# A hybrid encoder layer: mixing's norm as one product and a scaling on ScalarE, list values copied by ScalarE, first gate products with a wait per slice

**Profiler page.** The page is one execution under the profiler, slowest core; times in us unless marked ns, Lnnn a source line. Parts: engine busy times, 40 slices in busy tenths (PEclk is TensorE's granted clock), DMA queues, the critical chain, the costliest instruction groups (busy, mean ns, idle before and its releaser), DMA issues. The chain is left out here.

```text
span 1327.8 us, 21723 instructions
## 1 busy us (share of the span) xinstructions
PE 1174.8 (88%) x7322; PEld 1056.7 (80%) x7322; DVE 925.2 (70%) x1538; ACT 687.6 (52%) x1191; POOL 374.7 (28%) x437
## 2 busy tenths in 40 slices
PE   4999987898999999968999942999999999999960
PEld 4999986687888888856888732999999999999960
DVE  7755532588878777756666785777777777777738
ACT  4222222466667666653232231766676666677636
POOL 1322210265520000001231214234334434334317
PEclk9999998899999999988999975999999999999995
DMA  8244455932321011029645543788888998888738
GB/s 297 89 167 166 144 190 185 319 107 92 97 59 49 8 32 33 13 64 285 196 151 187 177 177 120 249 275 280 271 261 284 272 278 276 279 269 265 214 84 338
DMA packets 161219, 242.24 MB, mean 182 GB/s; under 512 B 13232, under 2 KB 123408, under 8 KB 161168
## 3 DMA queue, kind: packets, MB, share of 16 engines
q1 hardware_dynamic: 151312, 206.97, 47.2%
q0 software_dynamic: 9856, 34.61, 9.8%
HBM read 179.37 MB, written 62.18 MB: 182 GB/s over the span
## 5 line engine op out<-in xcount | busy, mean ns | idle before, releaser
L2178 PE MATMUL ps_gate_up<-xT_hi_lo,w_hi 128*128 128x384 f32 x896 | 262.9, 357 | 1.4 <-DVE xT_hi_lo L2107 1.4
L2179 PE MATMUL ps_gate_up<-xT_hi_lo,w_lo 128*128 128x192 f32 x896 | 225.2, 251 | 0.0
L2102 DVE TENSOR_TENSOR w_lo<-w_raw,w_hi 128x2048 fp32r<-128x2048 f32 x93 | 212.3, 2283 | 0.0
L2042 ACT ACTIVATE w_hi<-w_raw 128x2048 fp32r<-128x2048 f32 x92 | 175.6, 1909 | 0.0
L2179 PEld LDWEIGHTS ps_gate_up<-xT_hi_lo,w_lo 128*128 128x128 f32 x896 | 171.6, 192 | 0.6
L2178 PEld LDWEIGHTS ps_gate_up<-xT_hi_lo,w_hi 128*128 128x128 f32 x896 | 169.6, 189 | 2.4 <-issue 1.7
L979 DVE TENSOR_REDUCE neg_max<-ps_scores 128x1 f32<-128x1024 f32 (+1 forms) x80 | 97.7, 1221 | 42.1 <-PE ps_scores L76 41.7
L873 ACT ACTIVATE pT_hi<-ps_probsT 128x512 fp32r<-128x512 f32 x160 | 87.0, 596 | 72.6 <-PE ps_probsT L1107 72.2
L1959 POOL TENSOR_TENSOR d_wait_carrier<-d_zero 128x1 f32<-128x1 f32 x78 | 36.8, 471 | 275.0 <-PE ps_xT L2168 144.9
L991 DVE TENSOR_TENSOR pT_lo<-ps_probsT,pT_hi 128x512 fp32r<-128x512 f32 x160 | 101.4, 674 | 3.8 <-ACT pT_hi L873 3.8
L882 ACT ACTIVATE probs<-ps_scores,neg_max 128x1024 f32<-128x1024 f32 (+1 forms) x96 | 93.6, 980 | 14.6 <-DVE neg_max L979 14.4
(11 more groups left out here) (278 smaller groups left out, 3137.7 us busy)
## 6 DMA issues: line engine op xcount, KB each, us to landing
w_raw<-in_w_gate SPq DMA_DIRECT2D x32, 1024.0 KB, 7.0
w_raw<-in_w_up SPq DMA_DIRECT2D x32, 1024.0 KB, 8.4
w_raw<-in_w_down SPq DMA_DIRECT2D x32, 1024.0 KB, 6.4
scratch_x<-x SPq DMA_DIRECT2D x24, 512.0 KB, 2.7
scratch_v<-v_out SPq DMA_DIRECT2D x12, 512.0 KB, 5.2
v_hi_lo<-scratch_v SPq DMA_DIRECT2D x8, 768.0 KB, 5.3
x_again<-scratch_x SPq DMA_DIRECT2D x12, 512.0 KB, 4.4
scratch_acc<-acc_out SPq DMA_DIRECT2D x12, 512.0 KB, 3.4
```

The source lines that it names most:

```text
L2042: act.activation(w_hi[c][:, :], raw[:, c, :], ACT.Copy).then_inc(hi_done, 1)
L2102: nc.vector.tensor_tensor(w_lo[c][:, :], raw[:, c, :], f32(w_hi[c][:, :]), ALU.subtract).then_inc(lo_done, 1)
L2178: nc.tensor.matmul(ps[:, 0:2 * N], w_hi[chunk][:, at], xT[:, k, :], start=k == 0, stop=False)
L2179: nc.tensor.matmul(ps[:, 0:N], w_lo[chunk][:, at], xT[:, k, 0:N], start=False, stop=False)
```

**Old kernel.**

| what | value |
|---|---|
| median of 3 runs | 1328.25 us (1327.41 to 1329.02) |
| profiled execution, its own time | 1329.58 us |
| its span | 1327.8 us |
| TensorE busy | 1174.8 us, 88% |
| VectorE busy | 925.2 us, 70% |
| ScalarE busy | 687.6 us, 52% |
| GpSimd busy | 374.7 us, 28% |
| 660 to 695 us (mixing, middle): TensorE / VectorE / ScalarE busy | 35.00 / 21.58 / 9.33 us, clock 1.00 |
| 765 to 793 us (mixing, end): the same | 14.96 / 23.32 / 7.07 us, clock 0.76 |
| 793 to 809 us (top-k alone): the same | 0.02 / 15.39 / 6.24 us, clock 0.50 |
| 825 to 860 us (first expert): the same | 35.00 / 24.46 / 22.39 us, clock 0.96 |

**Reference program.**

```python
mix = jnp.einsum('bsm,md->bsd', jnp.concatenate([pool_out, attn_out], axis=-1), w_o)
x = _layer_norm(DEEPNORM_ALPHA * x + mix, ln1_g, ln1_b)          # (x - mu) * rstd * g + b
x = _layer_norm(DEEPNORM_ALPHA * x + _expert_choice_ffn(x, ...), ln2_g, ln2_b)

def _expert_choice_ffn(x, w_router, w_gate, w_up, w_down):
    aff = jax.nn.softmax(jnp.einsum('td,de->te', xt, w_router), axis=-1)
    gate, idx = lax.top_k(aff.T, cap)
    xe = xt[idx]
    h = jax.nn.silu(jnp.einsum('ecd,edf->ecf', xe, w_gate)) * jnp.einsum('ecd,edf->ecf', xe, w_up)
    ye = jnp.einsum('ecf,efd->ecd', h, w_down) * gate[..., None]
    out = jnp.zeros((t, d), x.dtype).at[idx.reshape(-1)].add(ye.reshape(-1, d))
```

**Patch.** The norm's first pass becomes (x - mean) * gain, which doesn't read the reciprocal deviation; ScalarE multiplies by it in the next step, and GpSimd adds the bias as before. The last tile's scaling and bias are one pass of VectorE. Two of the splits of expert weights on ScalarE move ahead of the end of the pipeline, into step 12. The four copies of the values into the lists go to ScalarE. In the experts' stage the wait for all four pairs of slices of the turned rows becomes one wait per slice in the first gate group.

```diff
@@ ScalarE, step of mixing
+                if has(s, 1) and not (isinstance(s, int) and s == N_TILES):
+                    act.wait_ge(rstd_done, s)
+                    act.wait_ge(centred, s)
+                    act.activation(x1[:, 1 - slot, :], x1[:, 1 - slot, :], ACT.Copy, scale=rstd[:, 1 - slot:2 - slot]).then_inc(scaled, 1)
                 if has(s, 2):
                     act.wait_ge(logits_done, s - 1)
                     act.activation(logitsT[:, :], ps_r[:, 0:P], ACT.Copy).then_inc(logits_copied, 1)
+                if isinstance(s, int) and s == N_TILES:
+                    for c in range(2):
+                        split_expert(c)
...
             steps(act, step)
-            act.wait_ge(wo_done, N_TILES)
-            for c in range(experts.EARLY):
-                act.wait_ge(experts.loaded[c], 16)
-                act.activation(experts.hi[c][:, :], experts.raw[:, c, :], ACT.Copy).then_inc(experts.hi_done, 1)
+            for c in range(2, experts.EARLY):
+                split_expert(c)
+            act.wait_ge(topk_step, TOPK_STEPS - 4 - 1)
+            for part in range(4):
+                act.activation(list_row(1, part), found_in(value, part), ACT.Copy).then_inc(values_listed, 1)
@@ VectorE, step of mixing
-                    dve.wait_ge(rstd_done, s + 1)
-                    nc.vector.tensor_scalar(x1[:, slot, :], x1[:, slot, :], moments[:, slot, 0:1], rstd[:, slot:slot + 1],
-                                            ALU.subtract, ALU.mult).then_inc(centred, 1)
-                    dve.wait_ge(centred, s + 1)
-                    nc.vector.tensor_tensor(x1[:, slot, :], x1[:, slot, :], ln_g[:, :], ALU.mult).then_inc(scaled, 1)
+                    dve.wait_ge(stats_done, s + 1)
+                    nc.vector.scalar_tensor_tensor(out=x1[:, slot, :], in0=x1[:, slot, :], scalar=moments[:, slot, 0:1], in1=ln_g[:, :],
+                                                   op0=ALU.subtract, op1=ALU.mult).then_inc(centred, 1)
                     if isinstance(s, int) and s == N_TILES - 1:
                         dve.wait_ge(x1_done, s)
-                        dve.wait_ge(scaled, s + 1)
-                        nc.vector.tensor_tensor(x1[:, slot, :], x1[:, slot, :], ln_b[:, :], ALU.add).then_inc(x1_done, 1)
+                        dve.wait_ge(rstd_done, s + 1)
+                        dve.wait_ge(centred, s + 1)
+                        nc.vector.scalar_tensor_tensor(out=x1[:, slot, :], in0=x1[:, slot, :], scalar=rstd[:, slot:slot + 1], in1=ln_b[:, :],
+                                                       op0=ALU.mult, op1=ALU.add).then_inc(x1_done, 1)
@@ VectorE, lists: the four index rows stay, the four value rows go
-            for x, source in enumerate((index, value)):
-                for part in range(4):
...
+            for part, first_token in enumerate((0, HALF_SAMPLE, S_SAMPLE, S_SAMPLE + HALF_PROMPT)):
+                to, got = list_row(0, part), found_in(index, part)
...
@@ TensorE
             pe.wait_ge(topk_step, TOPK_STEPS)
+            pe.wait_ge(values_listed, 4)
...
-            def gate_or_up(ps, chunk, f, done):
+            def gate_or_up(ps, chunk, f, done, e=None):
 
                 for k in range(KD):
+                    if e is not None and k < 4:
+                        pe.wait_ge(x_lo_done, 4 * e + k + 1)
...
             def gate_up(e):
-                pe.wait_ge(x_lo_done, 4 * e + 4)
                 for f in range(FT):
...
-                    gate_or_up(ps_g, GATE[f // 2], f, g_done)
+                    gate_or_up(ps_g, GATE[f // 2], f, g_done, e if f == 0 else None)
```

More of the change, by code:

```diff
@@ L1277, in phase_mix @@
         topk_step, lists_turned, lists_copied = m.sem("c_topk_step"), m.sem("c_lists_turned"), m.sem("c_lists_copied")
+        values_listed = m.sem("c_values_listed")
         merge_step, half_known = m.sem("c_merge_step"), m.sem("c_half_known")
@@ L1287, in phase_mix, with found_in, list_row @@
         PROMPT_FIRST = 8 * JOIN
-        TOPK_STEPS = 3 * (JOIN + PROMPT_ROUNDS) - 1 + 8
+        TOPK_STEPS = 3 * (JOIN + PROMPT_ROUNDS) - 1 + 4
+        def found_in(source, part):
+            rows = quarter(part)
+            got = source[rows, 0:CAP_SAMPLE] if part < 2 else source[rows, PROMPT_FIRST:PROMPT_FIRST + CAP_PROMPT]
+            if part % 2:
+                got = got[:, ::-1]
+            return got if part < 2 else got.unsqueeze(1).to_broadcast([N_EXPERTS, 2, CAP_PROMPT])
+        def list_row(x, part):
+            to = lists[quarter(part), x, :]
+            return to if part < 2 else to.rearrange("p (a c) -> p a c", a=2)
         block = ctx.enter_context(nc.Block())
@@ L1438, in _, with split_expert @@
                     round_pool(0, 0)
+            def split_expert(c):
+                act.wait_ge(wo_done, N_TILES)
+                act.wait_ge(experts.loaded[c], 16)
+                act.activation(experts.hi[c][:, :], experts.raw[:, c, :], ACT.Copy).then_inc(experts.hi_done, 1)
             def step(s, slot=None):
                 slot = s % 2 if slot is None else slot
+                if has(s, 1) and not (isinstance(s, int) and s == N_TILES):
+                    act.wait_ge(rstd_done, s)
+                    act.wait_ge(centred, s)
+                    act.activation(x1[:, 1 - slot, :], x1[:, 1 - slot, :], ACT.Copy, scale=rstd[:, 1 - slot:2 - slot]).then_inc(scaled, 1)
                 if has(s, 2):
@@ L1606, in _ @@
             dve.wait_ge(topk_step, n)
-            found = slice(PROMPT_FIRST, PROMPT_FIRST + CAP_PROMPT)
-            for x, source in enumerate((index, value)):
-                for part in range(4):
[L1610 to L1623, removed]
+            for part, first_token in enumerate((0, HALF_SAMPLE, S_SAMPLE, S_SAMPLE + HALF_PROMPT)):
+                to, got = list_row(0, part), found_in(index, part)
+                if part == 0:
+                    nc.vector.tensor_copy(to, got).then_inc(topk_step, 1)
+                else:
+                    nc.vector.tensor_scalar(to, got, float(first_token), None, ALU.add).then_inc(topk_step, 1)
+            assert n + 4 == TOPK_STEPS
             dve.wait_ge(lists_turned, 1)
```

**Estimate beforehand.** TensorE bounds most of mixing, VectorE's chain the stretch from the last output product to the lists. 3.0 + 1.75 - 0.5 + 1.0 + 1.2 = 6.45 us less gave 1321.8 us, range 1319.3 to 1325.8.

**After the run.** About level: a run takes 0.31% less time than it did.

| | before | after |
|---|---|---|
| median | 1330.80 us (20 runs, 1325.64 to 1335.11) | 1326.19 us (20 runs, 1323.56 to 1329.07) |
| ratio | | 0.9969, 95% interval 0.9958 to 0.9979 |
| profiled execution / span | 1329.58 / 1327.8 us | 1327.00 / 1325.1 us |
| TensorE / VectorE busy | 1174.8 / 925.2 us | 1175.3 / 910.8 us |
| ScalarE / GpSimd busy | 687.6 / 374.7 us | 700.4 / 383.9 us |

The change is faster by 0.31%, about 4.1 us of 1330.8, where 6.45 us (0.49%) had been forecast; the plain difference of the two medians is 4.6 us. The forecast of 1321.8 us was counted from 1328.25 us, the median of the first 3 runs of the kernel before, and over 20 runs that median is 1330.80 us. The two traces differ by 2.7 us in span, which is one pair of runs; single runs of one kernel scatter by several us, so the traces are used for the lengths of stages and the medians for the whole.

What follows compares the result with a forecast made beforehand.

Steps and rivals of the forecast that it cites:

- Minus some 0.5 us because GpSimd now splits expert weights beside the last pass: In the last tile's norm: GpSimd's splitting of expert weights beside the last pass takes some 0.5 us off the gain.
- The gain ahead of the last tile: Tile 9's norm brings the early top-k rounds forward by 1.75 to 3.7 us; 2.4 to 3.6 us saved, 3.0 taken.
- its clock term: On TensorE after the early top-k rounds: perhaps the following products take 0.39 us instead of 0.63 us.
- The two waits of 0.75 and 1.82 us: TensorE's 1.82 us wait for the affinities and the 0.75 us before it go.
- The last tile's norm, 1.75 us less: On VectorE's chain: the norm loses a 0.94 us wait and a 0.81 us pass, 1.75 us less.
- Four copies of values to ScalarE, 1.0 us less: At the lists: four copies, 0.97 us, go to ScalarE beside the last index search, saving 1.0 us.
- The waits by slice, 1.2 us of a wait of 1.4 us: In expert 0: first gate products start before the last slice, so about 1.2 us of a 1.4 us wait goes.
- The way to slower: In each expert's first gate row: three added waits interrupt TensorE, costing 9.6 us, ending near 1331.4 us; slower given 0.05.
- ScalarE has room for the scaling: Through most of mixing: ScalarE, busy 9.33 us of 35, takes the scaling easily.

**Why the forecast of 6.45 us came out at 4.1 us.**

The main cause of the outcome is that the change pays back more than half of its gains through two splits of expert weights that it moved forward; the forecast had a tenth of that loss. (To split a weight, ScalarE writes its rounded part and GpSimd subtracts that from it.) From tile 9 to tile 11 the new norm gained 4.48 us, and the shorter last norm, the lists on ScalarE and the slice waits would have added about 1.2, 1.0 and 1.6 us, 8.3 us in all. GpSimd's subtractions, released early by ScalarE, took 5.0 us of that back: VectorE's passes waited for them on the path that sets the end. With only those two splits put back behind the pipeline, the changed kernel took 1321.07 us, a ratio of 0.9929 (0.9917 to 0.9941) against 0.9969 (0.9958 to 0.9979) with them.

The forecast time was 1321.8 us and the median came out at 1326.19 us, 4.4 us above it. Of these, 2.55 us are not the change's: the forecast was counted from 1328.25 us, the median of 3 runs of the kernel before, and over 20 runs that median is 1330.80 us. The rest is the gain that is missing. It would have been larger if the step up to the last tile hadn't gained 1.5 us more than forecast; that the two errors partly cancelled is luck.

Point by point:

- **"Minus some 0.5 us because GpSimd now splits expert weights beside the last pass": this term of the sum failed.** It was taken for a slowing in part; it is a wait until GpSimd's instruction has ended. GpSimd began its first subtraction at 773.96 us, 0.11 us ahead of VectorE's last pass, and that pass took 5.47 us instead of 1.28. The 128x16 product of the affinities, issued at 782.87 us, ended at 783.95 us, with GpSimd's second subtraction (783.92 us), and took 1.08 us instead of 0.23. Together 5.0 us, ten times the term. The rows read for the forecast had the size in them: the scaling of the attention part took 2.65 us from 748.48 to 751.13 us, beside a bias add of GpSimd that ran from 748.21 to 750.58 us. That isn't 0.69 us stretched by some factor: it is the rest of GpSimd's add, 2.1 us, and then nearly the pass itself. By the same reading a subtraction of 4.5 us costs up to some 4.4 us (an estimate: 4.5 less the 0.14 us by which the 2.65 us fall short of 2.10 + 0.69); the one ahead of the last pass cost 4.2 us. Holding back GpSimd alone, with ScalarE's splits still early, brought the pass to 1.28 us and the ratio to 0.9925 (0.9911 to 0.9938), though the DMA engines were busier under it (share 0.43 against 0.07); moving only the splits forward in the kernel before cost 0.59%, with two passes of 5.41 and 5.33 us instead of 1.23 and 1.22. The Trainium skill, SBUF — State Buffer, section Summary: rules for kernel authors, says of such a pair that "the second one to issue fully blocks until the first finishes". These runs agree with it, and ScalarE's splits disturbed nothing.
- **The gain ahead of the last tile, taken as 3.0 us of a possible 2.4 to 3.6: it was 4.48 us.** The mechanism was right, and its clock term was too small. VectorE reached the first early top-k round 5.21 us instead of 8.84 after the sum of tile 9 began (the sum is its adding of the residual): 1.96 us from the scaling of the attention part, which no longer waits for GpSimd's add, and 1.7 us from the norm. TensorE's pause at 756 to 759.6 us went, and with it the stretch behind it at a clock of 0.65, where a product took 0.63 us and now takes 0.39. The two waits of 0.75 and 1.82 us were read rightly: from the sum of tile 9 to the sum of tile 11 TensorE was idle for 2.58 us, and now never is. That left 0.4 us of the 3.0 for the faster products, at most 1.0 us of the 3.6. They gave 1.90 us: the same 160 instructions kept TensorE busy for 28.73 us at a mean clock of 0.95, and now do so for 26.83 us at 1.00. This stretch is 26.83 us long in every run that has the new norm, with TensorE busy throughout, so a still faster VectorE would gain nothing there.
- **The last tile's norm, 1.75 us less: it is 1.21 us less (7.29 to 6.08 us) where no split disturbs it.** GpSimd's power of a 128x1 column, which used to run alone, now runs beside VectorE's first pass and takes 1.40 us instead of 0.55. It ends 0.4 us after that pass, and is read here as the same wait the other way round; no run tests this by itself, and the 0.19 us addition just ahead of it, beside the same pass, isn't longer. VectorE waits for the power for 0.50 us, where the forecast had no wait left. In the other eleven tiles ScalarE takes that wait, and TensorE is busy all the same.
- **Four copies of values to ScalarE, 1.0 us less: right.** 0.97 us of copies left VectorE, TensorE's wait for the lists fell from 17.00 to 16.00 us, and the way from the last norm to the turned lists from 29.22 to 28.22 us where GpSimd doesn't disturb the affinities.
- **The waits by slice, 1.2 us of a wait of 1.4 us: 1.7 us.** From the first turned rows to the first gate product it was 4.95 us and is 3.24 us (from the turned lists on it is 1.56 us less, as the gathered rows came 0.15 us later). The products follow the transposes at once, and at 0.53 us per pair, at a clock of 0.52, they are slow enough for each slice to be there in time.
- **The way to slower, three more waits per expert at 0.2 us each, 9.6 us in all: it doesn't happen.** From the first gate product to the end it was 503.65 us and is 503.90 us, and from 824 us on TensorE waits for no other engine.
- **ScalarE has room for the scaling: right.** It is busy 12.67 us of the 35 from 660 to 695 us, up from 9.33, and TensorE is busy for all 35 in both.

With the terms at their measured size, 4.48 + 1.21 + 1.0 + 1.56 - 5.0 is 3.25 us; the ratio says 4.1 us, with 2.8 to 5.6 us as its interval.

**What to carry to other kernels.**

Before moving work onto GpSimd, or releasing it earlier, list what VectorE issues while it runs. SBUF is the on-chip memory in which these tiles lie. A VectorE pass with two SBUF operands that comes just behind a GpSimd instruction costs the rest of that instruction, so a long one (4.5 us here) must not start while VectorE carries the critical path. A VectorE row that is far longer than its usual length, and ends with or shortly after a GpSimd row, is this wait, though the profile counts it as busy. Filling idle time of a side engine is free only if it doesn't gate the engine that sets the end: here one wait on GpSimd, or the old place of two splits, is worth more (5.0 us) than the whole measured gain of the change (4.1 us).

**What the runs showed of the hardware that wasn't expected.**

- The wait is shown inside the row and not as idle time: 5.47, 5.41 and 5.33 us for passes of 1.2 to 1.3 us, in the fused pass and in the two plain ones alike. A 128x16 `TENSOR_SCALAR` with one tensor operand is caught too: 1.08 and 1.17 us instead of 0.23.
- The top-k instructions aren't caught: 0.67 to 0.69 us for each `MAX8` and `MATCH_REPLACE8` of 512 columns with GpSimd's splits beside them or not, so GpSimd's work is harmless under the search itself.
- It works both ways: GpSimd's second subtraction took 5.50 us instead of 4.52 where VectorE's pass came in between, as the line below shows for the changed kernel (shortest, median and longest in ns). The Trainium skill, GPSIMD Engine Reference, section 3.1, gives 4497 ns for a float32 `tensor_tensor` addition of this width; the shortest subtraction here, 4502 ns, agrees:

```profile
L1427 POOL TENSOR_TENSOR w_lo<-w_raw,w_hi x3: 4502/4519/5495, 774.0 to 793.5; 128x2048 fp32r<-128x2048 f32 x3
```
